# State space chunks: the two fp32r products of every chunk take 128 rows in place of 116 and 41

### Which function is being tuned?

```python
acs = jnp.cumsum(dt * A, axis=2)
diff = acs[:, :, :, None] - acs[:, :, None, :]
decay = jnp.exp(jnp.where(causal, diff, -jnp.inf))
cb = jnp.einsum('bclgn,bcsgn->bclsg', Cm, Bm)
w = cb[..., None] * decay * dt[:, :, None]
y_diag = jnp.einsum('bclsgr,bcsgrp->bclgrp', w, x)
```

### Which lines change?

In `s1` both products read all 128 partitions of their operands; `cut_s` gets 128 rows, of which those from 64 up are zero, by one more GpSimd memset at the start. `pick`, `cut` and `identr` have 128 rows already, and rows 41 to 127 of `acs_r` are zero from a memset that was there before. The number of columns stays.

```diff
-        cut_s = sb("cut_s", [NS, NS], F32R)
+        cut_s = sb("cut_s", [P, NS], F32R)
...
-                    ctm = (cut if c else cut_s)[0:lb, 0:lb].unsqueeze(1).to_broadcast([lb, HG, lb])
-                    pe.matmul(bc_bank[0:lb, 0:HG * lb], identr[0:lb, 0:lb], ctm, start=True, stop=False)
+                    ctm = (cut if c else cut_s)[:, 0:lb].unsqueeze(1).to_broadcast([P, HG, lb])
+                    pe.matmul(bc_bank[0:lb, 0:HG * lb], identr[:, 0:lb], ctm, start=True, stop=False)
...
-                        mm = pe.matmul(bc_bank[0:L, 0:HG * L], pick[0:32 + NCH, c - 1:c].to_broadcast([32 + NCH, L]),
-                                       acs_r[0:32 + NCH, 0:HG * L], start=False, stop=True)
+                        mm = pe.matmul(bc_bank[0:L, 0:HG * L], pick[:, c - 1:c].to_broadcast([P, L]),
+                                       acs_r[:, 0:HG * L], start=False, stop=True)
...
-            pool.tensor_scalar(cut_s[:], upto_s[:], -NEG, NEG, ALU.mult, ALU.add).then_inc(consts, 1)
+            step(pool.memset(cut_s[:].bitcast(F32), 0.0))
+            pool.tensor_scalar(cut_s[0:NS, :], upto_s[:], -NEG, NEG, ALU.mult, ALU.add).then_inc(consts, 1)
```

### Where does the old version spend its time?

How to read it: one execution, slowest core, us unless ns; L and a number is a source line. 1 busy time by engine, 2 the same in 40 slices (tenths; PEclk the granted TensorE clock), 3 DMA queues, 4 the chain that set the end, 5 groups by cost and what they waited for, 6 DMA issues and landing times.

```text
span 3302.3 us, 48825 instructions
## 1 busy us (share of the span) xinstructions
PE 3216.6 (97%) x19000; PEld 3049.1 (92%) x19000; DVE 1517.2 (46%) x2665; ACT 896.4 (27%) x1533; POOL 1006.9 (30%) x866
## 2 busy tenths in 40 slices
PE   7999999999999998999999999999979999999998
PEld 6994999999999997898998989989869999999997
DVE  3007263233322349566575756757574232223334
ACT  4226241111111123443333424333322111111112
POOL 5114252223222224323233232322343222223220
PEclk9999999999999999999999999999989999999999
DMA  4110111111111111121211111121101111111111
GB/s 122 39 38 18 33 46 45 43 40 44 44 44 44 39 44 32 33 67 32 61 34 46 54 38 55 34 59 35 46 28 45 45 38 44 44 44 44 44 40 59
DMA packets 224647, 147.64 MB, mean 45 GB/s; under 512 B 6659, under 2 KB 206435, under 8 KB 224481
## 3 DMA queue, kind: packets, MB, share of 16 engines
q1 hardware_dynamic: 224344, 145.90, 15.1%
q10 hardware_dynamic: 176, 0.02, 0.0%
HBM read 131.18 MB, written 15.44 MB: 44 GB/s over the span
## 4 chain that ended last, share of the span: by engine, by line
PE 86%; DVE 6%; issue 4%; POOL 2%; ACT 1%; DMA 0%; POOLq 0%; DVEq 0%; SPq 0%; ACTq 0%
PE bank L623 74%; PE bank L614 3%; PE bank L1035 2%; PE bank L1040 1%; DVE arena L1676 1%; PE bank L1041 1%; POOL arena L2280 1%; PE bank L1010 1%; PE bank L772 1%; POOL wlo L2110 1%; PE bank L782 1%; PE bank L783 1%; DVE arena L1703 1%; PE bank L1152 0%; PE bank L1006 0%
## 5 line engine op out<-in xcount | busy, mean ns | idle before, releaser
L623 PE MATMUL bank<-xhi,whi 128*128 128x368 f32 x3840 | 1283.0, 334 | 17.9 <-POOL xlo L2131 5.5
L623 PE MATMUL bank<-xlo,whi 128*128 128x368 f32 x3840 | 1271.6, 331 | 0.0
L623 PE MATMUL bank<-xhi,wlo 128*128 128x368 f32 x3840 | 1268.4, 330 | 0.0
L2110 POOL TENSOR_TENSOR wlo<-stage,whi 128x1024 fp32r<-128x1024 f32 x192 | 466.0, 2427 | 1435.6 <-ACT whi L1190 1435.5
L623 PEld LDWEIGHTS bank<-xhi,whi 128*128 128x128 f32 x3840 | 724.5, 189 | 31.5 <-issue 18.2
L623 PEld LDWEIGHTS bank<-xlo,whi 128*128 128x128 f32 x3840 | 723.3, 188 | 3.4 <-issue 0.3
L623 PEld LDWEIGHTS bank<-xhi,wlo 128*128 128x128 f32 x3840 | 723.7, 188 | 0.0
L623 PE MATMUL bank<-ahi,whi 128*128 128x368 f32 x1440 | 492.8, 342 | 10.3 <-DVE h L1965 6.1
L623 PE MATMUL bank<-alo,whi 128*128 128x368 f32 x1440 | 477.4, 332 | 0.0
L623 PE MATMUL bank<-ahi,wlo 128*128 128x368 f32 x1440 | 477.3, 331 | 0.0
L1190 ACT ACTIVATE whi<-stage 128x1024 fp32r<-128x1024 f32 x220 | 231.0, 1050 | 640.2 <-PE bank L623 637.0
(11 more groups left out here) (223 smaller groups left out, 2985.0 us busy)
## 6 DMA issues: line engine op xcount, KB each, us to landing
stage<-in_ssd_w_in SPq DMA_DIRECT2D x48, 512.0 KB, 4.0
stage<-in_ffn_w_gate SPq DMA_DIRECT2D x44, 512.0 KB, 3.8
stage<-in_ffn_w_up SPq DMA_DIRECT2D x44, 512.0 KB, 3.8
stage<-in_ffn_w_down SPq DMA_DIRECT2D x44, 512.0 KB, 3.7
stage<-in_cf_w_pw SPq DMA_DIRECT2D x24, 512.0 KB, 4.1
arena<-in_state_ssm SPq DMA_DIRECT2D x16, 512.0 KB, 4.7
out_ss_s<-arena SPq DMA_DIRECT2D x16, 512.0 KB, 3.3
stage<-in_ssd_w_out SPq DMA_DIRECT2D x16, 512.0 KB, 5.2
```

The costliest lines, as they stand in the source:

```text
L623: mm = pe.matmul(bank[b][:, 0:TC], w[:, slot, w0:w0 + P], x[:, k, cs], start=n == 0, stop=n == 3 * len(offs) - 1)
L2110: pool.tensor_tensor(wlo[:, slot, :], stage[:, slot, :], whi[:, slot, :].bitcast(F32), ALU.subtract)\
```

### How long did it take before?

| what | value |
|---|---|
| time, median of 3 runs | 3306.17 us (3304.14 to 3306.63) |
| span of the profiled execution | 3302.3 us |
| TensorE matmul (PE) busy | 3216.6 us, 97% |
| TensorE weight load (PEld) busy | 3049.1 us, 92% |
| VectorE, GpSimd, ScalarE busy | 46%, 30%, 27% |
| chain that ended last, by engine | PE 86%, DVE 6%, issue 4% |
| L1006 (triangle), 116 rows | 72 matmuls, 368 to 471 ns, 1361.8 to 2392.4 us |
| L1010 (running sums), 41 rows | 72 matmuls, 458 to 467 ns; 72 loads, 172 ns |

### Faster or slower?

New time over old: 0.9936, so faster.

The kernel with the change took 3285.68 us (median of four runs; 3283.59 to 3287.81) against 3306.4 us (3304.14 to 3308.42) for the kernel before: a ratio of 0.9936, 95% interval 0.9924 to 0.9949, or 20.7 us less. The span of the profiled execution went from 3302.3 to 3283.8 us.

The account below looks back on a forecast made before the run. It took TensorE to bound the scan. Savings of 0.09, 0.19 and 0.10 us made 0.38 us per chunk, 27 us over 72 chunks; less 6 us returned, net 21 us, so 3285 us, range 3275 to 3297.

Parts of the forecast that it names:

- TensorE bounds the scan: In the scan: TensorE is busy almost throughout and carries the chain of waits, so time saved in its queue moves the end.
- two exposed loads: Around the 41-row running sums: their weight load waited 0.29 us and the turn's load 0.22 us, neither loaded ahead.
- 0.09 us ahead of the running sums: Between triangle and running sums in a prompt chunk: the distance falls from 0.30 to 0.21 us.
- 0.19 us behind them: Between running sums and first turn in a prompt chunk: 0.40 us less 0.21 us is saved.
- 0.10 us in the turns: In the turns behind the running sums: about 0.10 us saved, one third of their 0.30 us of loading.
- 0.38 us in each of 72 chunks, 27 us: Prompt chunks, 8 x 9 = 72: the whole saving per chunk, 0.38 us, and over all of them, 27 us.
- 16 waits of the output turns for VectorE: At the output turns: 16 chunks give back 0.38 us each in waits for VectorE, 6 us.
- The sampled chunk gains nothing: In the sampled chunk: no gain, as its triangle still stands beside 64-row products.
- The net 21 us: Whole kernel: 27 us saved less 6 us returned, giving 3285 us.
- The rival, that a broadcast column as weights holds the load back: At the weight loads: nothing is hidden, and memset and wider reads give 3313 us; slower by over 0.2% had chance 0.03.

### Why was the prediction right?

The main cause is that a matmul of at most 64 rows, put between matmuls of more rows, keeps TensorE from loading weights ahead, once on the way in and once on the way out. The running sums' product had 41 rows between a triangle of 116 rows and turns of 128. With the sums' rows alone raised to 128 the kernel took 3286.0 us, as with the whole change (3285.68 us, before 3306.4 us). With 72 rows it took 3288.25 us, and with 64 rows 3306.12 us, as before. With the triangle alone raised to 128 rows there was no gain (3312.96 us). In the traces the idle time of 0.29 us in front of the sums' load and 0.22 us in front of the turns' load is there with 41 and 64 rows and gone with 72 and 128.

The Trainium skill, TensorEngine Tiling (Array Packing), Key Properties, says that changing the tiling mode drains TensorE. The Trainium skill, TensorEngine Tiling (Array Packing), Available Configurations, lists modes of 128, 64 and 32 rows. If the row count of a plain matmul sets its mode, which neither section says, the step between 64 and 72 rows is a change from the 64-row to the 128-row mode. The traces agree with that: the load, and with it the matmul, waits at 64 rows (0.29 us of idle time) and not at 72. The Trainium skill, TensorE: Matmul & The Clock Gate, LDWEIGHTS, says that the row count does not matter for the length of a load. The traces nearly agree: with 116 columns 172 ns for 41 and for 64 rows, 178 to 180 ns for 72 and for 128. What matters here is when the load can start.

Point by point:

- TensorE bounds the scan, so what it saves moves the end. Right: the 0.32 us saved per chunk arrived, a chunk with its dense work going from 5.17 to 4.85 us, and of 23 us in all the kernel gained 20.7 us.
- Not the pace of the columns, but two exposed loads are the cost. Right: 464 columns take 0.21 us from start to start after, as worked out from the dense matmul's 0.17 us for 368, with 116 rows as with 128.
- 0.09 us ahead of the running sums and 0.19 us behind them. Right: 0.09 and 0.18 us.
- 0.10 us in the turns, a whole load of one turn. Mis-sized: 0.05 us. Three turns take 0.33 us from start to start even with the first load hidden.
- 0.38 us in each of 72 chunks, 27 us. It was 0.32 us, 23 us.
- 16 waits of the output turns for VectorE give back 0.38 us each, 6 us. Mis-sized: 8 waits gave back 0.33 us each, 2.6 us (4.5 to 7.1 us in all). Each group has two such waits; only the first has a shortened chunk part in front of it, the one at the end of the group does not (0.28 us before and after in seven of the eight groups).
- The sampled chunk gains nothing, as its triangle stands beside 64-row products. Right in the outcome (0.26 us from triangle to next matmul, before and after), but the reason is not borne out: before, both had 64 rows and the load behind the triangle was late all the same, and after, the triangle's own load is still late behind a product of 116 rows. Why stays open. That the triangle brings nothing in the prompt chunks either follows from the same reading, and showed when the triangles alone got 128 rows (no gain).
- The net 21 us (3285 us) met the measured 20.7 us because the two mis-sized terms, 4 us too much saved and 3.4 us too much given back, nearly cancel. That it was met so closely is luck; the mechanism is not.
- The rival, that a broadcast column as weights holds the load back, is excluded: the column is broadcast after the change as before, and its 72 loads go ahead. The time given with it, 3313 us by the memset and the wider reads, was measured only where the triangles alone were widened (3312.96 us); no trace shows where that run lost its time, and with the running sums widened too the kernel took 3285.68 us.

### What carries over to other kernels?

Look in the weight loads' timeline for loads that begin together with their own matmul and have idle time marked as issue in front of them; where their row count crosses 64 against the neighbours', pad the rows with zeros that are there already, to anything over 64 if the neighbours are over 64 too. Here the padding was worth 0.32 us for one such matmul between two others, without longer streaming and with a load of 178 in place of 172 ns. Look at the columns of the weights as well: a load of 64 columns behind one of 116 was late here with 128 rows in both, and rows of zeros did nothing for the sampled chunk, whose weights have 64 columns. Padding pays where TensorE sets the end, and comes back where the next instruction waits for another engine: here 0.33 us in one wait of each group.

### What did the runs show of the hardware that had not been expected?

The granted clock fell for one short stretch of the scan's first group in four of the six profiled executions, and a trace comparison has to leave that out. Behind a wait of 0.51 us for VectorE in group 0 the kernel before ran at half of full speed (0.50, which is 1.2 of 2.4 GHz), 0.55 on the mean over the 3.8 us of work there; the kernel after ran the same work at 1.00 behind a wait of 0.61 us. Windows of the kernel before (us, PE, PEld, DVE, ACT and POOL busy, granted clock, DMA share, GB/s):

```profile
1365.60:1368.80 3.20, 3.20 (x15) 3.00 (x14) 0.00 (x0) 0.81 (x4) 0.71 (x2) 0.50 0.00 0
1365.20:1369.00 3.80, 3.73 (x18) 3.47 (x18) 0.40 (x3) 1.10 (x4) 1.11 (x3) 0.55 0.06 18
```

and of the kernel after, the same work:

```profile
1367.20:1369.30 2.10, 2.07 (x17) 1.98 (x18) 0.36 (x2) 1.10 (x4) 1.07 (x3) 1.00 0.18 54
```

It makes some 1.6 us (from the turns at 1365.27 to the dense work at 1368.99 it took 3.72 us, after 2.08 us, from 1367.23 to 1369.31). The kernel with 64 rows of sums has the stretch at the same work (0.56). The kernels with the triangles alone widened and with the running sums alone at 128 rows have it some 5 us earlier, behind a wait of 1.17 us for ScalarE; the window of the latter:

```profile
1360.40:1363.60 3.20, 3.20 (x13) 2.65 (x13) 0.00 (x0) 0.59 (x1) 0.29 (x2) 0.50 0.00 0
```

The kernel with 72 rows and the one with the change have none in the scan, though the latter waits 1.17 us at the same place. So it does not go with the gain: of the three kernels that gained, one has it, and all three without the gain have it.

The start of the scan also moves from execution to execution: the first triangle stood at 1339.60 us before, at 1341.75 with the change, and at 1341.29 to 1343.73 in the four experiments, of which three have no added memset. A single pair of profiles (18.5 us apart here) therefore tells the gain less well than the period of a group does.
